# Router ahead of the shared expert, and a split expert sort, in a two-layer mixture-of-experts trunk

### What does this kernel compute?

```python
def moe_ffn(h, p):
    scores = jax.nn.sigmoid((h @ p['router_w']).astype(jnp.float32))        # 64 experts
    sel = scores + p['router_bias']
    group_score = lax.top_k(sel.reshape(T, N_GROUPS, per_group), 2)[0].sum(-1)
    _, group_idx = lax.top_k(group_score, TOPK_GROUPS)                      # 4 of 8 groups
    ...
    _, expert_idx = lax.top_k(jnp.where(expert_mask, sel, -jnp.inf), TOP_K) # 6 experts
    gate = jnp.take_along_axis(scores, expert_idx, axis=1)
    gate = gate / jnp.sum(gate, -1, keepdims=True) * ROUTED_SCALE
    ...
    # each token's rows through its six experts, weighted by gate and added
    acc, _ = lax.scan(expert_block, ...)          # swiglu(h[tok], w_gate[e], w_up[e], w_down[e])
    shared = swiglu(h, p['sh_w_gate'], p['sh_w_up'], p['sh_w_down'])
    return acc[:T] + shared
```

### Which lines change?

TensorE computes the logits of all tiles ahead of most of the shared expert's products, and `positions` comes ahead of one of its gate and up steps; half of the tiles' shared down products now follow the one-hot products, where one did before. ScalarE takes the exponentials ahead of the shared expert's outputs. The shared expert's gate and up sums alternate between two banks. Its weights get a semaphore of their own, `sh_in`, so that the norm waits for the modulation rows and the router's weights alone. VectorE sorts 24 experts ahead of the one-hot matrices and the other 40 later, in between and behind them, and the index tables are written ahead of the token gates. `order_ready` counts two parts per layer now. The output store of the last tiles waits on `y_used` in place of a semaphore that is gone.

```diff
                 for m, nm in enumerate(("sh_w_gate", "sh_w_up")):
-                    sp.dma_start(sh_gu[:, m], A[nm][l].rearrange("(p k) n -> p k n", p=P)).then_inc(ms["in"], 16)
-                sp.dma_start(sh_dn, A["sh_w_down"][l].rearrange("(p k) n -> p k n", p=P)).then_inc(ms["in"], 16)
+                    sp.dma_start(sh_gu[:, m], A[nm][l].rearrange("(p k) n -> p k n", p=P)).then_inc(ms["sh_in"], 16)
+                sp.dma_start(sh_dn, A["sh_w_down"][l].rearrange("(p k) n -> p k n", p=P)).then_inc(ms["sh_in"], 16)
 
                 for i in tiles_of(l):
                     sp.wait_ge(h_ready, NT * (l + 1) + sum(len(tiles_of(a)) for a in range(l)) + i + 1)
...
                                 if j == 3:
                                     end_phase(sp, "sp")
+                                    sp.wait_ge(ms["order_ready"], 2 * l + 2)
                                     sp.wait_ge(S.g_in[0], 16 * (base // 4 + 1))
                                     of = expert(2)
                                     load_gate_up(S, of, 2)
...
                             load_down(S, of, j)
                     walk(sp, body)
 
-                sp.wait_ge(ms["order_ready"], l + 1)
+                sp.wait_ge(ms["order_ready"], 2 * l + 1)
                 most = sp.value_load(cnti[0:1, 0:1], min_val=0, max_val=NT * P)
                 load_walk(main, E * l)
                 with sp.If(most > 0):
...
                 seen(mixT_ready, 2 * nt)
 
-                pe.wait_ge(ms["in"], seen(ms["in"], 16 * (5 + 2 * (len(tiles_of(l)) // 2))))
+                pe.wait_ge(ms["in"], seen(ms["in"], 16 * (2 + 2 * (len(tiles_of(l)) // 2))))
                 turned = seen(hT_ready, 0)
                 nt = len(tiles_of(l))
 
...
@@ -1272,10 +1273,14 @@
 
                 def shared_gate_up(i):
 
-                    if i >= 1:
-                        pe.wait_ge(ms["shg_ready"], shared + i)
+                    if i == 0:
+                        pe.wait_ge(ms["sh_in"], seen(ms["sh_in"], 48))
+                    elif i == 1:
+                        pe.wait_ge(y_used, y_before + nt - 1)
+                    else:
+                        pe.wait_ge(ms["shg_ready"], shared + i - 1)
                     for k in range(KD):
-                        last = mm(pb[:, 5, :], hT[:, k, i * P:(i + 1) * P], sh_gu[:, :, k, :], start=(k == 0), stop=(k == KD - 1))
+                        last = mm(pb[:, SHARED_BANK[i % 2], :], hT[:, k, i * P:(i + 1) * P], sh_gu[:, :, k, :], start=(k == 0), stop=(k == KD - 1))
                     last.then_inc(ms["shgu_sum"], 1)
 
                 def shared_down(i):
...
@@ -1316,29 +1321,30 @@
 
                 shared = seen(ms["shg_ready"], 0)
                 h_turn(0)
+                h_turn(1)
                 logits(0)
-                h_turn(1)
                 logits(1)
-                shared_gate_up(0)
                 if nt > 2:
                     h_turn(2)
+                    shared_gate_up(0)
+                    h_turn(3)
                     logits(2)
+                    logits(3)
                     shared_gate_up(1)
-                    h_turn(3)
-                    logits(3)
+                    shared_gate_up(2)
                     shared_down(0)
-                    shared_gate_up(2)
                     positions()
+                    shared_gate_up(3)
                     shared_down(1)
-                    shared_gate_up(3)
-                    shared_down(2)
                 else:
+                    shared_gate_up(0)
+                    positions()
                     shared_gate_up(1)
-                    positions()
                     shared_down(0)
                 for i in range(nt):
                     table_step(i)
-                shared_down(nt - 1)
+                for i in range(nt // 2, nt):
+                    shared_down(i)
                 for nm in ("shg_ready", "act_ready", "aT_ready", "sh_ready"):
                     seen(ms[nm], nt)
                 pe.wait_ge(ms["sh_ready"], seen(ms["sh_ready"], 0))
...
@@ -1674,25 +1680,16 @@
                     ac(ex.rearrange("p i e -> p (i e)")[:, 0:nt * E], pb[:, 4, 0:nt * E], ACT.Exp, scale=-1.0).then_inc(ms["ex_ready"], 1)
 
                 shared = seen(ms["act_ready"], 0)
-                turned(0)
-                turned(1)
-                if nt > 2:
-                    gate_up_out(0)
-                    turned(2)
-                    gate_up_out(1)
-                    turned(3)
-                    logits_out()
-                    for i in range(2):
-                        shared_out(i)
-                        gate_up_out(i + 2)
-                    for i in range(2, nt):
-                        shared_out(i)
-                else:
-                    logits_out()
-                    for i in range(nt):
-                        gate_up_out(i)
-                    for i in range(nt):
-                        shared_out(i)
+                for i in range(nt):
+                    turned(i)
+                logits_out()
+                for i in range(2):
+                    gate_up_out(i)
+                for i in range(2, nt):
+                    gate_up_out(i)
+                    shared_out(i - 2)
+                for i in range(nt - 2, nt):
+                    shared_out(i)
                 seen(ms["act_ready"], nt)
                 end_phase(act, "act")
 
...
                     dve.wait_ge(y_used, sent(y_used))
                     if i == 0:
-                        dve.wait_ge(ms["in"], seen(ms["in"], 16 * (5 + 2 * (nt // 2))))
+                        dve.wait_ge(ms["in"], seen(ms["in"], 16 * (2 + 2 * (nt // 2))))
                     if i == 1 and nt > 2:
                         ffn_norm(0)
                     if i >= 1 or nt == 2:
...
@@ -2206,19 +2203,24 @@
                     step(V.max_index(expert_at[:, 8 * n:8 * n + 8], by_size[:, 8 * n:8 * n + 8], key))
                     step(V.match_replace(key_left, by_size[:, 8 * n:8 * n + 8], of, -1e9))
 
-                for n in range(MANY // 8):
+                for n in range(MANY // 8 + 1):
                     eight(n, key_left if n else key)
                 step(V.tensor_scalar(room, key, by_size[:, MANY - 1:MANY], float(CAP - FEW), ALU.is_ge, ALU.mult))
                 step(V.tensor_scalar(room, room, float(FEW), None, ALU.add))
                 step(V.tensor_tensor(spill, pb[:, 0, nt * E:(nt + 1) * E], room, ALU.subtract))
                 step(V.tensor_reduce(cntf, spill, AX.X, ALU.max))
                 V.tensor_scalar(cnti, cntf, 0.0, None, ALU.max)
-                for n in range(MANY // 8, E // 8):
-                    eight(n, key_left)
                 ranks = order.rearrange("p (g j) -> p g j", j=4)
                 V.tensor_copy(ranks[:, :, 0], expert_at[:, 0:MANY])
-                V.tensor_copy(ranks[:, :, 1:4], expert_at[:, MANY:E].rearrange("p (g j) -> p g j", j=3)).then_inc(ms["order_ready"], 1)
+                V.tensor_copy(order[:, 1:4], expert_at[:, MANY:MANY + 3]).then_inc(ms["order_ready"], 1)
                 dve.wait_ge(ms["order_ready"], sent(ms["order_ready"]))
+
+                def sort_rest(ns):
+                    for n in ns:
+                        eight(n, key_left)
+                    if ns[-1] == E // 8 - 1:
+                        V.tensor_copy(ranks[:, 1:, 1:4], expert_at[:, MANY + 3:E].rearrange("p (g j) -> p g j", j=3)).then_inc(ms["order_ready"], 1)
+                        dve.wait_ge(ms["order_ready"], sent(ms["order_ready"]))
 
                 def slots(b, step):
 
...
@@ -2258,13 +2260,16 @@
                 slots(0, step)
                 dve.wait_ge(ms["h_out"], 16 * (sum(len(tiles_of(a)) for a in range(l)) + nt))
                 for i in range(nt):
+                    if i == 2:
+                        sort_rest(range(MANY // 8 + 1, 6))
                     if i >= 2:
                         dve.wait_ge(ms["tab_sum"], seen(ms["tab_sum"]))
                     slots_of(i).then_inc(ms["onehot_ready"], 1)
                 dve.wait_ge(ms["onehot_ready"], sent(ms["onehot_ready"], nt))
-                token_gates()
+                sort_rest(range(6 if nt > 2 else MANY // 8 + 1, E // 8))
                 dve.wait_ge(ms["tab_sum"], seen(ms["tab_sum"], 2))
                 index_tables(step).then_inc(ms["index_ready"], 1)
+                token_gates()
                 end_phase(dve, "dve")
 
                 def dve_walk(S, base):
```

More of the change, by code:

```diff
@@ L201, in trunk_kernel @@
         mod_out = sem("mod_out")
-        x_done = sem("x_done")
         tokens_in = sem("tokens_in")
@@ L446, in trunk_kernel @@
         gx = arena[:, R0:R0 + 4 * D].rearrange("p (j d) -> p j d", j=4)
-        ms = {n: sem("m_" + n) for n in ("in", "h_out", "logit_sum", "shgu_sum", "ex_ready", "shg_ready", "act_ready", "aT_sum",
+        ms = {n: sem("m_" + n) for n in ("in", "sh_in", "h_out", "logit_sum", "shgu_sum", "ex_ready", "shg_ready", "act_ready", "aT_sum",
```

(17 more changed lines are left out.)

### What does the profiler show before the change?

The page is one execution under the profiler, slowest core; times in us unless marked ns, Lnnn a source line. Parts: engine busy times, 40 slices in busy tenths (PEclk is TensorE's granted clock), DMA queues, the critical chain, the costliest instruction groups (busy, mean ns, idle before and its releaser), DMA issues.

```text
span 2447.6 us, 40983 instructions
## 1 busy us (share of the span) xinstructions
PE 2056.4 (84%) x15851; PEld 1162.1 (47%) x15851; DVE 794.2 (32%) x1651; ACT 384.9 (16%) x822; POOL 432.3 (18%) x601
## 2 busy tenths in 40 slices
PE   5998898788889898898996789788668999999992
PEld 1333476664555444444443356466444444444541
DVE  3212176645471111111112734465461111111114
ACT  0111332221201110111110013132101111111110
POOL 0000001111112222222221110111112322223221
PEclk8999898999879999999998899799879999999996
DMA  9676010003049999999996820100238999999983
GB/s 369 230 272 223 3 44 2 3 11 126 35 169 336 377 390 371 391 376 363 371 384 255 303 92 1 44 3 12 117 156 317 399 381 378 383 382 385 372 346 138
DMA packets 150220, 569.61 MB, mean 233 GB/s; under 512 B 26664, under 2 KB 36776, under 8 KB 116177
## 3 DMA queue, kind: packets, MB, share of 16 engines
q1 hardware_dynamic: 125520, 530.03, 56.8%
q0 software_dynamic: 24576, 37.82, 4.5%
HBM read 567.66 MB, written 46.22 MB: 251 GB/s over the span
## 4 chain that ended last, share of the span: by engine, by line
PE 53%; DMA 28%; DVE 9%; ACT 4%; issue 3%; SPq 2%; POOL 1%; POOLq 0%; DVEq 0%; ACTq 0%; PEldq 0%
DMA arena<-in_exp_w_up_dram 24%; PE pb L1358 11%; PE pb L875 7%; PE pb L1377 4%; PE pb L1361 3%; PE pb L854 3%; PE pb L1058 2%; PE pb L1278 2%; PE pb L812 1%; PE pb L909 1%; PE pb L943 1%; PE pb L1133 1%; PE pb L954 1%; PE pb L1011 1%; PE pb L912 1%
## 5 line engine op out<-in xcount | busy, mean ns | idle before, releaser
L1361 PE MATMUL pb<-arena 128*64 128x256 f32 x3072 | 353.8, 381 | 18.2 <-DMA arena<-in_exp_w_up_dram 17.6
L1358 PE MATMUL pb<-arena 128*128 128x512 f32 x512 | 262.2, 669 | 76.8 <-DMA arena<-in_exp_w_up_dram 70.7
L1361 PEld LDWEIGHTS pb<-arena 128*64 128x64 f32 x3072 | 215.5, 134 | 138.7 <-issue 41.3
L2289 DVE TENSOR_TENSOR arena<-arena,pb 128x128 f32<-128x128 f32 (+1 forms) x128 | 41.4, 323 | 668.8 <-ACT arena L1717 652.6
L854 PE MATMUL pb<-arena 128*128 128x128 f32 x1136 | 158.8, 285 | 63.9 <-DVE arena L1758 55.0
L1358 PEld LDWEIGHTS pb<-arena 128*128 128x128 f32 x512 | 106.8, 214 | 211.9 <-issue 210.6
L854 PEld LDWEIGHTS pb<-arena 128*128 128x128 f32 x1136 | 129.8, 144 | 126.5 <-issue 69.8
L875 PE MATMUL pb<-arena 128*128 128x464 f32 (+3 forms) x480 | 185.2, 544 | 3.4 <-ACT arena L1452 3.4
L1377 PE MATMUL pb<-arena 128*64 128x512 f32 x768 | 186.0, 604 | 1.6 <-DVE arena L2295 1.6
L1717 ACT ACTIVATE arena<-pb 128x128 f32<-128x128 f32 (+1 forms) x128 | 39.4, 308 | 931.8 <-PE pb L1361 466.7
L2334 POOL TENSOR_TENSOR arena<-arena 128x8 f32<-128x8 f32 (+1 forms) x42 | 71.5, 1701 | 576.5 <-DVE arena L1749 311.4
(11 more groups left out here) (300 smaller groups left out, 2687.3 us busy)
## 6 DMA issues: line engine op xcount, KB each, us to landing
arena<-in_exp_w_gate_dram SPq DMA_DIRECT2D x128, 1024.0 KB
arena<-in_exp_w_up_dram SPq DMA_DIRECT2D x128, 1024.0 KB
arena<-in_exp_w_down_dram SPq DMA_DIRECT2D x128, 1024.0 KB, 22.0
arena<-in_ada_w_dram SPq DMA_DIRECT2D x40, 1024.0 KB, 7.6
arena<-y_rows SPq DMA_DIRECT2D x36, 512.0 KB, 6.9
arena<-mod_rows SPq DMA_DIRECT2D x17, 512.0 KB, 6.9
arena<-in_ada_w_dram SPq DMA_DIRECT2D x4, 2048.0 KB, 15.0
arena<-in_w_in_dram SPq DMA_DIRECT2D x4, 1920.0 KB, 16.9
```

The source lines that it names most:

```text
L1358: last = mm(pb[:, 2 + j % 2, :], gT[:, j % 2, k, :], ring_gu[:, j, :, k, :], start=(k == 0), stop=(k == KD - 1))
L1361: last = mm(pb[f * FEW:(f + 1) * FEW, 2 + j % 2, 0:FF], gT_few[:, j % 2, k, :], ring_gu[:, j, :, k, f * P:(f + 1) * P], start=(k == 0), st ...
```

### What were the times without the change?

| | |
|---|---|
| time, median of three runs | 2445.25 us |
| span of the profiled execution | 2447.6 us |
| TensorE busy | 2056.4 us (84%) |
| VectorE busy | 794.2 us (32%) |
| ScalarE busy | 384.9 us (16%) |
| GpSimd busy | 432.3 us (18%) |
| chain of work that ended last | TensorE 53%, DMA 28%, VectorE 9%, ScalarE 4%, issue 3% |
| granted TensorE clock, mean | 0.917 |

### Did it help?

The kernel now needs 1.3% less time.

The kernel after the change took 2415.98 us (median of four runs, 2413.14 to 2419.76) against 2447.38 us for the kernel before, timed beside it (median of four, 2444.01 to 2450.41). The ratio is 0.9874, with a 95% interval of 0.9857 to 0.989: 27 to 35 us less. The profiled executions have spans of 2417.9 us after and 2447.6 us before, 29.7 us apart.

The account below looks back on a forecast made before the run. The prediction took the DMA-bound expert walks as the long part, started by the chain from router to gather. 9.5 us in the second layer and 7 in the first, 16.5 us off 2445.25, gave 2429 us, range 2420 to 2440.

Parts of the forecast that it names:

- the first layer's term: First layer, ahead of the walk: index tables about 14 us sooner, an extra shared down product taking about 7 back; about 7 us left.
- the second layer's: Second layer, ahead of the walk: gate and up product moved, sort split, against a possible memset clash; taken as 9.5 us.
- The walks move with their start: Both expert walks: DMA 96% busy in the first, nothing inside gets shorter; an earlier first turn should move the end too.
- the positions were to come 7 us sooner: First layer's router: last logits 9 us sooner, so positions, at 679.55 us before, some 7 us sooner.
- pushes the barrier back by about 7: First layer, behind the tables: two shared down products instead of one, the second delaying the barrier by about 7 us.
- the barrier and no longer the gather opens the walk: First layer, walk's first turn: TensorE, no longer the gather, opens the walk, leaving about 7 us of gain.
- the earlier norm and the first tile's logits nearly cancel: Second layer: an earlier norm gives 3 us, which the first tile's logits, no longer hidden in its wait, take back.
- moving the gate and up product behind the positions: Second layer, TensorE: the 7.15 us shared gate and up product no longer stands ahead of the positions; about 5 us.
- The sort was right with 4.6 us for five rounds: Second layer, VectorE: five sort rounds of 0.92 us each go behind the one-hot matrices; 4.6 us.
- GpSimd's memset: Second layer: the memset may fall into the one-hot writes, costing 1 to 2 us.
- The rival: Whole kernel: unmoved DMA-bound walks, extra down product, slower clock and memset cost more than won; 2452 us; slower by over 0.2%: 0.03.

### Why was the prediction wrong?

The forecast was 2429 us, range 2420 to 2440; the kernel took 2416. The direction and the path by which time is won held, and the gain was 31 us where 16.5 were forecast. Of the 15 us that were missing, 5.5 are in the first layer's term, 4.1 in the second layer's, and some 5 in a stage that the sum didn't have.

**The main cause.** The stretches between the token mixer and the walk over the experts, one in each layer, got 12.5 and 13.6 us shorter, 26.1 of the 29.7 us between the two profiled executions. With the change in the first layer alone this stage took 95.2 us instead of 107.7, and with the change in the second layer alone 72.7 instead of 86.4. The chain from the router's logits over the positions and the one-hot matrices to the table products has less of the shared expert ahead of it, and 24 experts are sorted ahead of the one-hot matrices, not all 64: in the first layer the table products began 15.9 us sooner, in the second the one-hot matrices 12.5 us sooner.

**The walks move with their start: right.** The prediction took them for bound by DMA and shifted as a whole. From their first turn on, the stretches took 632.6 and 606.9 us before and 633.1 and 608.0 after.

**First layer, 7 us forecast, 12.5 measured: this is the term that failed most.** The forecast let the work ahead of the barrier end 14 us sooner and gave 7 back for a second shared down product behind the table products. The first part was near: the positions were to come 7 us sooner and came 8.9, and the table products ended 15.5 us sooner (97.1 us into the stage before, 81.6 after). The failed step is that the second shared down product "pushes the barrier back by about 7". From the end of the table products to the walk's first turn it was 10.6 us before and 13.6 after, so 3.0 us were paid, and 15.5 - 3.0 is the 12.5 measured. That the barrier and no longer the gather opens the walk was right, by half a microsecond: the first gather had landed at 721.0 us and ScalarE's last copy ended at 721.5.

The 3.0 us have three parts. The second product kept TensorE 5.2 us longer. Its matmuls took 3.67 us, where the prediction had taken 6.05 from the one that stood there before: that one came right after the table products, at a clock that was still partly at its lower level. The product that stands there now took 5.14 us in place of 6.05, 0.9 less. And 1.2 us were slack already, since the walk had waited for the gather, 3.4 us behind the last product, and now starts 2.2 us behind it. The next two fences are stretches of the matmuls of one shared down product each, the one of the kernel before and the second one of the kernel after. The columns are start and end, length, busy time of TensorE, its weight loads, VectorE, ScalarE and GpSimd with their instructions, the granted TensorE clock, the busy share of DMA, and GB/s.

```profile
722.90:728.90 6.00, 6.00 (x8) 2.34 (x8) 1.39 (x8) 0.00 (x0) 1.45 (x2) 0.60 0.00 1
```

```profile
716.79:720.46 3.67, 3.67 (x8) 1.40 (x8) 1.59 (x1) 0.00 (x0) 2.30 (x4) 1.00 0.42 132
```

The mean granted clock was 0.60 of full speed in the first, so mostly at the lower of the two levels (1.2 and 2.4 GHz), and 1.00 in the second. The same shows in the whole stage: the four shared down products took 6.62, 6.36, 3.67 and 6.05 us before, and 3.67, 3.67, 5.14 and 3.67 after. The prediction had no term for that.

**Second layer, 9.5 us forecast, 13.6 measured.** The terms that the prediction wrote down, 5 and 4.6 less 1 to 2 for the memset, come to 7.6 to 8.6 and not to 9.5. The positions came 6.1 us sooner (45.2 us from the last output product before, 39.1 after). The mask was ready 0.9 us sooner, as the earlier norm and the first tile's logits nearly cancel, which was forecast; the other 5.2 come from moving the gate and up product behind the positions, where 5 were forecast. The sort was right with 4.6 us for five rounds. GpSimd's memset was charged as a cost of 1 to 2 us and was a gain: in the kernel before it had already fallen on VectorE. The lines are from the timeline of the kernel before:

```profile
1801.03 3.51 POOL L2372 MEMSET arena<- 128x4096 f32 x1
...
1802.54 2.05 DVE L2211 TENSOR_SCALAR arena<-arena 128x64 f32<-128x64 f32 x1
```

That one operation took 0.26 us in the first layer, where no memset ran, and ended here just after the memset did. The Trainium skill, "SBUF — State Buffer", section "Who interferes with whom", says that a `tensor_scalar` can run in a mode that takes the port pair shared with GpSimd and that the one that comes second is then held up entirely; this trace agrees, with 2.05 us against 0.26. So 1.8 us came back.

After the change the memset does run under the one-hot writes, as feared, and it costs nothing there that shows. The lines are from the timeline of the kernel after, two of the four one-hot writes (`L2245`) and what GpSimd did beside them:

```profile
1784.17 1.44 POOL L2374 TENSOR_TENSOR arena<-arena 128x256 f32<-128x256 f32 x1 [9.04 <-ACT arena L1668]
1784.94 2.82 DVE L2245 TENSOR_TENSOR arena<-arena 128x4096 bf16<-128x4096 bf16 x1
...
1785.55 3.59 POOL L2377 MEMSET arena<- 128x4096 f32 x1
...
1787.68 2.28 DVE L2245 TENSOR_TENSOR arena<-arena 128x4096 bf16<-128x4096 bf16 x1
```

The write whose first 1.5 us ran beside the memset took 2.28 us, as one without any GpSimd work does. The one that took 2.82 us had begun beside GpSimd's product of two tensors, which itself took 1.44 us and not its 0.74. From the first one-hot write to the index tables it took 0.7 us longer than before, 0.5 of it in that write. The last piece is the gather: from its issue to the walk's first turn it was 6.0 us after the change and 7.8 before. In the traces of all kernels it is 6.0 to 6.9 us where the sort of the second layer is split (five traces) and 7.5 to 9.0 where it isn't (six); why isn't shown.

**The rival was wrong.** Walks that don't move up, an extra down product, a slower clock and the memset were to make it slower, 2452 us. The walks moved up, the extra down product cost 3.0 us against 15.5 won, the mean clock was higher in both stages (0.80 and 0.71 in place of 0.76 and 0.70), and beside the memset no one-hot write was seen to slow down.

**What the forecast didn't have.** The second layer's mixer, untouched, took 291.9 us after and 300.0 before in the profiled executions, all of it in TensorE's busy time (242.6 and 250.6 us) at a granted clock of 0.94 and 0.91. In further executions the unchanged kernel before took 299.0 and 294.9 us for it and the kernel after 295.5, so the length varied by 5.1 us in three executions of the one kernel and by 3.6 in two of the other, with nothing changed. The 26 us of the two stages alone lie just under the lower end of what was measured, 27 to 35 us, and taken off the 2447.4 us of the kernel before, timed beside it, they give 2421, still in the forecast range. The rest, some 5 us at the median, is of the size of the mixer's tendency to be shorter after the change, by 5.8 us on average over the 11 traces taken here (six with the first layer's old order, five with the new one).

What parts a long mixer from a short one does show in the traces. The rows are the stretch from 13 to 18 us into the mixer, for the kernel before in its first and third execution and for the kernel after in its first and second, with mixers of 300.0, 294.9, 291.9 and 295.5 us:

```profile
1467.26:1472.26 5.00, 5.00 (x11) 2.69 (x12) 2.08 (x12) 0.00 (x0) 1.64 (x1) 0.66 0.00 2
```

```profile
1471.25:1476.25 5.00, 4.61 (x14) 2.75 (x15) 2.61 (x14) 0.34 (x2) 1.64 (x1) 1.00 0.01 2
```

```profile
1458.21:1463.21 5.00, 4.52 (x14) 2.68 (x15) 2.70 (x14) 0.42 (x2) 1.64 (x1) 1.00 0.01 2
```

```profile
1453.14:1458.14 5.00, 5.00 (x12) 2.72 (x11) 1.74 (x11) 0.00 (x0) 1.64 (x1) 0.66 0.01 2
```

The granted clock there is 0.66 in the six longest mixers of the 11 and 1.00 in the five shortest, whichever kernel it was. In the first 6 us it is the other way round, 0.68 to 0.74 in the longest and 0.50 to 0.62 in the shortest, so the clock came up later in the short ones and was then at its full level where it was down for a part of the stretch in the long ones. The length thus goes with where the changes of the clock fall against the mixer's start. This was found in the traces afterwards and no run set it, so that it is the cause is likely and not shown; nor is it shown why four of five traces with the first layer's new order, and one of six with the old one, have the short form. A pause of 0.78 us in the kernel before and of 1.49 in the kernel after, ahead of the mixer, did not change which form the traced execution had. The range had no room for a stage that runs at two clock levels.

### What carries over to other kernels?

- When a piece of work is added behind a barrier's last work, don't price it at the duration of the piece that stands there: that one may run at the low clock and hide a wait for something else. Here 7 us were charged; the piece took 5.2 us, and 3.0 were paid.
- Look at what the kernel already pays for a clash that the change might bring. The memset that was feared had been costing 1.8 us all along, and nothing was seen of it where it was feared.
- Two reorderings on engines that feed each other can be worth far less apart than together. In the first layer the router's order alone gave 5.8 us, the split sort alone lost 1.1 us, and both together gave 12.5; a test of the sort by itself in that layer would have thrown it away.
- Before a difference between two single traces is put down to a change, see what the same stage does in another execution of the same kernel. An untouched stage of some 295 us differed by 5.1 us between executions of one kernel here.

### What did the runs show of the hardware?

- The second layer's token mixer, a stage of 3907 matmuls, many of them short and dependent on each other, took 291 to 303 us with the same TensorE instructions in eleven executions. Its length went with the mean granted TensorE clock: 0.94 in the stage of 291.9 us, 0.93 in one of 294.9, 0.91 in the one of 300.0, 0.89 in the longest, 302.9 us. From 13 to 18 us into the stage the granted clock was 0.66 in the six longest and 1.00 in the five shortest. The Trainium skill, "TensorE: Matmul & The Clock Gate", section "What's actually happening", says that the monitor behind the clock runs freely and isn't reset when a kernel starts; that an unchanged kernel showed both 300.0 and 294.9 us fits it, and no run here isolates it.
- With the same code, a `tensor_scalar` of 64 columns on VectorE took 2.05 us while a GpSimd memset ran, 1.13 us where it began nearer to the memset's end (in the kernel with the split sort alone), and 0.26 us without one.
- A `tensor_tensor` of 128x4096 bf16 on VectorE took 2.28 us with its first 1.5 us beside a GpSimd memset, as it did without one. Begun beside a GpSimd `tensor_tensor` of 128x256, which a memset then followed, it took 2.82 us, and that one took 1.44 to 2.04 us in place of 0.74.
- GpSimd's copy of a 128x1 column took 1.77 us beside a product of two 128x1536 tensors on VectorE, and 0.18 us without it. The Trainium skill, "SBUF — State Buffer", section "Who interferes with whom", has this case too: a VectorE instruction with two inputs in SBUF holds up a GpSimd instruction that reads SBUF. The trace of the kernel with the split sort alone agrees, to the end times of the two, 729.05 and 729.09 us.
- Eight matmuls of 128x512 took 6.05 us in the kernel before and 5.14 in the kernel after right behind 256 matmuls of 4 columns, at a granted clock of 0.60 and 0.71, and 3.67 us as the second such group behind them, at 1.00.
